# Plain float32 gates and feed-forward with a deeper weight ring, in an eight-core decoder layer

### What is the reference?

```python
def rmsnorm(x, g): return x * rsqrt(mean(x * x) + EPS) * g

z = h @ w_in                                   # h = rmsnorm(x)
a_u, b_h, b_b, b_c, c_uv, d_in, g_in = split(z)
a_out = pool_mix(concat(pool_prev, a_u))       # windows 2/4/8/16
b_out = b_b * causal_dwconv(concat(sconv_prev, b_c * b_h), sconv_w)        # 3 taps
c_u, c_v = split(gelu(c_uv)); c_out = c_u * chunk_spatial_mix(layernorm(c_v))
d_out = silu(layernorm(causal_dwconv(concat(cconv_prev, d_a * sigmoid(d_b)), cconv_w)))  # 31 taps
proj = einsum('blkw,kwd->blkd', [a_out, b_out, c_out, d_out], w_branch)
x = x + sum_k(sigmoid(g_in + b_gate) * proj) @ w_mix_out

m = rmsnorm(mem, norm_mem_g); k = m @ w_xk; v = m @ w_xv   # prompt rows; sample rows use the caches
p = softmax((rmsnorm(x) @ w_xq) @ k.T / 16); x = x + (p @ v) @ w_xo
x = x + square(relu(rmsnorm(x) @ w_ff1)) @ w_ff2
y = rmsnorm(x, norm_f_g)
# outputs: y, new_pool, new_sconv, new_cconv, k, v, c_vn of the sample rows
```

### What does the change do?

- The gates, f1 and f2 are multiplied in plain float32 throughout; the rounded copies and their remainders, the slots for them, and the reductions that added the two halves of a bank are gone from ScalarE, VectorE and GpSimd.
- The ring has six slots, and pairs of weights also go to six further homes while those tiles are not in use: up to 10 homes before the keys, 12 in the feed-forward.
- The key and value caches are loaded as soon as their homes are free. The states go out as one packed store from GpSimd, later in the queue, in place of seven small ones; the keys kept by the core are packed too.
- For keys and values, the two matmuls with the rounded weights become one of 512 columns, and VectorE adds the halves as it empties the bank (ScalarE emptied it before).
- The sample tokens' attention output is computed with the cache as the moving side, one head in each group of 32 columns of the array, and then transposed.
- The first loads are contiguous in HBM; the warm-up has 12 matmuls in place of 8; the last f2 unit takes its residual by a matmul with the identity, and the output leaves in three parts (3, 3 and 2 tiles).

```diff
+Y_TILES = (0, 3, 6, 8)
...
-RING = 4
+RING = 6
...
+def home_table():
+    order = [i % (RING + 4) for i in range(K_PAIR)]
+    order += [(K_PAIR + j) % RING for j in range(F1_PAIR - K_PAIR)]
+    at = (order[-1] + 1) % RING
+    last = [HOME_KEYS, HOME_KC] + [(at + j) % RING for j in range(RING)] + [HOME_MEM, HOME_MEM + 1, HOME_VALS, HOME_VC]
+    return order + [last[j % HOMES] for j in range(N_PAIRS - F1_PAIR)]
...
         @block.sync
         def _(sp):
+            def home_is_free(i):
+                if BEFORE[i] is not None:
+                    for j in range(2):
+                        sp.wait_ge(*has_left(2 * BEFORE[i] + j))
+                if i < F1_PAIR or BEFORE[i] is not None and BEFORE[i] >= F1_PAIR:
+                    return
+                if HOME_OF[i] == HOME_KEYS:
+                    sp.wait_ge(scored, 1)
+                    sp.wait_ge(keys_packed, 1)
+                if HOME_OF[i] == HOME_KC:
+                    sp.wait_ge(*is_done(("ss", 0)))
+                if HOME_OF[i] == HOME_VALS:
+                    sp.wait_ge(v_stored, 16)
+                    sp.wait_ge(*is_done(("o", KT - 1)))
+                if HOME_OF[i] == HOME_VC:
+                    sp.wait_ge(*is_done(("sv", 0)))
+                if HOME_OF[i] >= HOME_MEM:
+                    sp.wait_ge(*is_done(("v", KT - 1)))
...
-                    for j in range(2):
-                        sp.wait_ge(*has_left(2 * (i - RING) + j))
-                sp.dma_start(ring[:, i % RING, :], weights_d[i]).then_inc(ring_in[i % RING], 16)
...
             for j, x_half_in in enumerate((x_in, x_in2)):
                 rows, tiles = slice(j * half, (j + 1) * half), slice(j * half * P, (j + 1) * half * P)
-                sp.dma_start(x[:, rows, :], x_d[:, rows, :]).then_inc(x_half_in, 16)
-                sp.dma_start(ring[:, 0, tiles], weights_d[0, :, tiles]).then_inc(first_in[j], 16)
-            sp.dma_start(ring[:, 0, panel_width:], weights_d[0, :, panel_width:]).then_inc(ring_in[0], 16)
+                sp.dma_start(x[:, rows, :], x_d[j]).then_inc(x_half_in, 16)
+                sp.dma_start(ring[:, 0, tiles], first_d[j]).then_inc(first_in[j], 16)
...
                 pair(i)
                 if i == 2:
                     sp.dma_start(cols[:, KT:], cols_d[:, KT:]).then_inc(cols_in, 16)
-                if i == RING:
+                if i == 3:
                     sp.dma_start(mem_in, mem_d).then_inc(mem_got, 16)
-                if i == RING + 1:
+                if i == 7:
                     sp.dma_start(mats[:, :], mats_d).then_inc(mats_in, 16)
                 if i == PANEL_OF["p", 0] // 2:
-                    sp.wait_ge(*is_done(("g", BRANCHES * KT - 1)))
-                    sp.dma_start(k_cache[:, :, :], kc_d).then_inc(kc_in, 16)
-                    sp.dma_start(v_cache[:, :, :], vc_d).then_inc(vc_in, 16)
-                    sp.wait_ge(*is_out(("a", CT - 1)))
-                    sp.wait_ge(*is_out(("bc", CT - 1)))
-                    sp.wait_ge(d_in_ready, CT)
-                    sp.wait_ge(states_set, 1)
-                    for out, ext, hist in ((pool_d, a_ext, POOL_H), (sconv_d, b_ext, SCONV_H),
-                                           (cconv_d, d_ext, CCONV_H)):
-                        end = ext_width(hist)
-                        sp.dma_start(out[:, 0], ext[:, :, TOK:TOK + hist]).then_inc(outs, 16)
-                        sp.dma_start(out[:, 1], ext[:, :, end - hist:end]).then_inc(outs, 16)
-                    sp.wait_ge(vn_ready, CT)
-                    sp.dma_start(sgu_v_d, cv[:, :, TOK:T]).then_inc(outs, 16)
-                if i == PANEL_OF["mix", 0] // 2:
-                    for m in range(KT):
-                        sp.wait_ge(*is_out(("k", m)))
-                    sp.dma_start(k_d, keys[:, :, 0:OWN_MEM]).then_inc(kv_stored, 16)
-                if i == PANEL_OF["f1", 0] // 2:
-                    for u in range(KT // 2):
+                    for place_at, cache, cache_d, got in ((HOME_KC, k_cache, kc_d, kc_in), (HOME_VC, v_cache, vc_d, vc_in)):
+                        for j in range(2):
+                            sp.wait_ge(*has_left(2 * LAST_IN[place_at] + j))
+                        sp.dma_start(cache[:, :, :], cache_d).then_inc(got, 16)
+                if i == PANEL_OF["v", V_EARLY] // 2:
+                    sp.wait_ge(states_packed, 1)
+                    sp.dma_start(states_d, states).then_inc(outs, 16)
+                    sp.wait_ge(keys_packed, 1)
+                    sp.dma_start(k_d, keys_own).then_inc(outs, 16)
+                if i == F1_PAIR + RING + 1:
+                    for u in range(0, KT, 2):
                         sp.wait_ge(*is_out(("v", u)))
-                    sp.dma_start(v_d, vals[0:OWN_MEM, 0, :]).then_inc(kv_stored, 16)
-            for j in range(Y_PARTS):
-                sp.wait_ge(*((y_ready, j + 1) if j < Y_PARTS - 1 else (y_last, 1)))
+                    sp.dma_start(v_d, vals[0:OWN_MEM, 0, :]).then_inc(v_stored, 16)
+            for j in (0, 2):
+                sp.wait_ge(y_ready, j + 1)
                 sp.dma_start(y_d[:, y_part(j), :], h[:, y_part(j), 0:T]).then_inc(outs, 16)
-            sp.wait_ge(outs, 16 * (7 + Y_PARTS))
+            sp.wait_ge(outs, 16 * 5)
...
-            def split_panel(j, of, pair, first, last):
...
-            after_gate = {1: c_var, 6: c_turn, 9: c_mix, 19: d_mean, 26: d_variance}
+            after_gate = {4: c_var, 9: c_turn, 12: c_mix, 20: d_mean, 26: d_variance}
             for i in range(BRANCHES * KT):
-                if i < G_EARLY:
-                    unit("g", i, tokens(HALO), T)
-                else:
-                    if i == G_EARLY:
-                        pe.wait_ge(h_lo, 2)
-                    split_unit("g", i, lambda k: h_pair[:, k, :, :])
+                unit("g", i, tokens(HALO), T)
...
-                out = bank(("k", m))[:, 0:N_MEM]
+                out = bank(("k", m))
+                both = out.rearrange("p (s t) -> p s t", s=2)
                 hi, lo = memory_weights(m)
                 for k in range(KT):
-                    mm(out, hi[:, k, :], mem_hi[:, k, :], start=k == 0, stop=False)
-                    mm(out, hi[:, k, :], mem_lo[:, k, :], start=False, stop=False)
-                    ins = mm(out, lo[:, k, :], mem_hi[:, k, :], start=False, stop=k == KT - 1)
+                    mm(both, hi[:, k, :], mem_pair[:, :, k, :], start=k == 0, stop=False)
+                    ins = mm(out[:, 0:N_MEM], lo[:, k, :], mem_hi[:, k, :], start=False, stop=k == KT - 1)
...
+                free(of)
                 if mt == 0:
-                    free(("v", u))
                     pe.wait_ge(kv_hi, KT + 2 * u + 2)
...
                 for k in range(KT):
-                    mm(out, mem_hi[:, k, rows], hi[:, :, k, :], start=k == 0, stop=False)
-                    mm(out, mem_hi[:, k, rows], lo[:, :, k, :], start=False, stop=False)
-                    ins = mm(out, mem_lo[:, k, rows], hi[:, :, k, :], start=False, stop=k == KT - 1)
-                if mt == MT - 1:
-                    ins.then_inc(unit_done, 1)
+                    mm(both, mem_hi[:, k, rows], w[:, :, :, k, :], start=k == 0, stop=False)
+                    ins = mm(both[:, 0], mem_lo[:, k, rows], w[:, 0, :, k, :], start=False, stop=k == KT - 1)
...
+            values_part(3, 0)
...
             pe.wait_ge(vc_in, 16)
             pe.wait_ge(*is_out(("st", 0)))
+            for hd in range(HEADS):
+                rows = slice(32 * hd, 32 * hd + 32)
+                for mt in range(MT):
+                    ins = mm(bank(("sv", 0))[rows, 0:HEAD_DIM], probs_s_t[:, mt, rows],
+                             v_cache[:, mt, HEAD_DIM * hd:HEAD_DIM * (hd + 1)], start=mt == 0, stop=mt == MT - 1)
+            ins.then_inc(unit_done, 1)
+            values_part(3, 1)
+            free(("sv_t", 0))
+            pe.wait_ge(*is_out(("sv", 0)))
+            for j in range(2):
+                ins = turn(bank(("sv_t", 0))[:, j * P:(j + 1) * P], sv[:, j * P:(j + 1) * P], ident)
+            ins.then_inc(unit_done, 1)
...
+                    ins = mm(bank(("o", m))[:, 0:TOK], vals[:, mt, m * P:(m + 1) * P], probs_t[:, MT * hd + mt, :],
+                             start=mt == 0, stop=mt == MT - 1)
...
+                unit("f1", n, gained_x2 if n == 0 else lambda k: x3[:, k, :], T)
...
-            free(("f2", m))
-            pe.wait_ge(hid_scaled, FT)
-            for j in range(4):
-                w = panel("f2", 4 * m + j)
-                for k in range(KT):
-                    n = KT * j + k
-                    ins = mm(bank(("f2", m))[:, 0:T], w[:, k, :], hidden[:, n, :], start=n == 0, stop=n == FT - 1)
-            ins.then_inc(unit_done, 1)
+                            pe.wait_ge(hid_scaled, n + 1)
+                        if m == KT - 1 and n == 0:
+                            mm(bank(("f2", m))[:, 0:T], ident, x2[:, m, :], start=True, stop=False)
```

(172 more changed lines are left out.)

215 lines of the change are left out of this document (63 added, 152 removed).

### Where does the old version spend its time?

One profiled execution on the slowest core, in us unless ns is written; L12 is line 12 of the kernel. 1 busy time (PEld: TensorE's weight loads), 2 busy tenths in 40 slices (PEclk: granted clock), 3 DMA queues, 4 the chain that ended last, 5 costly groups with the idle time before them and its releaser, 6 DMA issues.

```text
span 477.2 us, 9531 instructions; the slowest of 8 cores (467.1 to 477.2 us)
## 1 busy us (share of the span) xinstructions
PE 434.3 (91%) x3250; PEld 428.6 (90%) x3250; DVE 269.0 (56%) x474; ACT 173.4 (36%) x305; POOL 142.5 (30%) x177
## 2 busy tenths in 40 slices
PE   6998998999999956999999999999998988888882
PEld 6997998998999956999999899999998988888882
DVE  3453999699876311233122510358999876685622
ACT  2122122655767400011123612245666544434301
POOL 0007660004240010332100000115767477793300
PEclk8999999999999985888888888888889888897887
DMA  7999986869878999878925530668877676554201
GB/s 203 328 330 322 289 284 216 278 221 309 295 273 270 101 40 294 279 228 264 317 96 189 210 135 1 214 239 233 306 262 253 194 247 236 213 178 176 89 0 47
DMA packets 20605, 103.31 MB, mean 217 GB/s; under 512 B 6576, under 2 KB 7728, under 8 KB 8400
## 3 DMA queue, kind: packets, MB, share of 16 engines
q1 hardware_dynamic: 20416, 102.72, 71.0%
q10 hardware_dynamic: 144, 0.00, 0.0%
HBM read 101.69 MB, written 1.03 MB: 215 GB/s over the span
## 4 chain that ended last, share of the span: by engine, by line
PE 62%; DVE 13%; DMA 11%; issue 7%; SPq 4%; ACT 2%; DVEq 0%; ACTq 0%
PE ps L441 22%; PE ps L503 15%; DMA ring<-weights 11%; PE ps L611 7%; PE ps L508 6%; DVE w_split L988 5%; SPq L398 2%; DVE conv L1024 2%; PE ps L585 2%; PE ps L586 2%; PE ps L587 2%; PE ps L736 2%; SPq L397 1%; DVE big L1117 1%; ACT w_split L769 1%
## 5 line engine op out<-in xcount | busy, mean ns | idle before, releaser
L769 ACT ACTIVATE w_split<-ring 128x1024 fp32r<-128x1024 f32 x76 | 80.3, 1057 | 64.6 <-PE ps L503 59.8
L441 PE MATMUL ps<-h,ring 128*128 128x136 f32 (+2 forms) x704 | 87.3, 286 | 2.7 <-DMA ring<-weights 2.3
L441 PEld LDWEIGHTS ps<-h,ring 128*128 128x128 f32 x704 | 86.2, 195 | 3.3 <-issue 3.2
L988 DVE TENSOR_TENSOR w_split<-ring,w_split 128x1024 fp32r<-128x1024 f32 x57 | 77.3, 1376 | 0.0
L1308 POOL TENSOR_TENSOR w_split<-ring,w_split 128x1024 fp32r<-128x1024 f32 x19 | 46.8, 2462 | 82.1 <-ACT w_split L769 81.9
L508 PE MATMUL ps<-hid_pair,w_split 128*128 128x136 f32 x224 | 55.4, 252 | 11.3 <-DVE w_split L988 11.3
L503 PE MATMUL ps<-hid_pair,w_split 128*128 128x272 f32 x224 | 65.3, 382 | 0.0
L508 PEld LDWEIGHTS ps<-hid_pair,w_split 128*128 128x128 f32 x224 | 49.9, 225 | 12.6 <-issue 12.5
L503 PE MATMUL ps<-x_pair,w_split 128*128 128x272 f32 x224 | 58.7, 356 | 1.9 <-DVE w_split L988 1.9
L508 PE MATMUL ps<-x_pair,w_split 128*128 128x136 f32 x224 | 50.0, 244 | 0.0
L503 PEld LDWEIGHTS ps<-hid_pair,w_split 128*128 128x128 f32 x224 | 49.2, 222 | 0.1
(11 more groups left out here) (192 smaller groups left out, 737.2 us busy)
## 6 DMA issues: line engine op xcount, KB each, us to landing
ring<-weights SPq DMA_DIRECT2D x91, 1024.0 KB, 6.4
mats_s<-mats SPq DMA_DIRECT2D x1, 1150.0 KB, 14.5
big<-mem SPq DMA_DIRECT2D x1, 1024.0 KB, 13.4
k_cache_s<-k_cache SPq DMA_DIRECT2D x1, 1024.0 KB, 10.2
v_cache_s<-v_cache SPq DMA_DIRECT2D x1, 1024.0 KB, 20.1
x_in<-x SPq DMA_DIRECT2D x2, 332.0 KB, 5.2
y<-h SPq DMA_DIRECT2D x4, 136.0 KB
ring<-weights SPq DMA_DIRECT2D x2, 256.0 KB, 6.5
```

Of the source, the lines that this page charges most:

```text
L441: ins = mm(bank((n, i))[:, 0:width], w[:, k, :], rhs(k), start=k == 0, stop=k == KT - 1)
L769: f(part_of(j, 0), raw(SPLIT[j]), ACT.Copy).then_inc(split_hi, 1)
L988: v.tensor_tensor(part_of(j, 1), raw(SPLIT[j]), part_of(j, 0).bitcast(F32), ALU.subtract).then_inc(split_lo[j % SLOTS], 1)
```

### How long did it take before?

| | |
|---|---|
| time, median of three runs | 481.96 us (478.05 to 489.67) |
| span of the profiled execution (no time of its own is recorded beside it) | 477.2 us; cores 467.1 to 477.2 us |
| TensorE busy (matmul) | 434.3 us, 91% |
| VectorE, ScalarE, GpSimd busy | 269.0, 173.4, 142.5 us |
| read from HBM by the core | 101.69 MB, 215 GB/s over the span |

### Faster or slower?

New time over old: 0.8354, so faster.

| | before | after |
|---|---|---|
| time, median of four | 482.08 us (478.05 to 489.67) | 398.10 us (397.87 to 398.26) |
| ratio, 95% interval | | 0.8354 (0.8315 to 0.8393), faster |
| span of the profiled execution (its own time) | 477.2 us (not recorded) | 396.5 us (398.02 us) |
| TensorE busy | 434.3 us, 91% | 385.9 us, 97% |
| VectorE, ScalarE, GpSimd busy | 269.0, 173.4, 142.5 us | 154.4, 88.5, 64.1 us |

In some executions, of any of these kernels, two or more cores are granted 0.81 of the clock for some 160 us, and they end later; ratios leave out executions in which the dies differ.

The account below looks back on a forecast made before the run. TensorE, busy 91% of the span, was taken to bound the kernel where the change acts. 482 - 12 - 3 - 14 - 5 = 448 us, with 5 more counted for a fuller clock, gave 443 us, range 425 to 460.

Parts of the forecast that it names:

- the plain feed-forward panel: Feed-forward: a plain panel priced at 2.25 us, from a stretch at 0.81 clock; 1.85 us at the full clock.
- the low clock of the middle stages: Stretch after 294 us at 0.81 clock: kept; full clock in part of the feed-forward, 25 us at most, counted as 5.
- the feeding of the split feed-forward panels: Feed-forward after 314.5 us: 63 split panels at 2.43 us become plain ones at 2.25 us, minus 12 us.
- the hole before the branch projections: Before the branch projections: 10.5 us wait for weights plus some 4 us of low-clock restart nearly all removed, minus 14 us.
- The smaller terms: Split removed from 20 gate panels, about 3 us; key and value pass, decode values and shorter end, about 5 us.
- The rival to slower: First 150 us: denser work brings 0.81 clock, and the hole stays as VectorE empties key banks; about 493 us, chance 0.02.

Follow-up runs that it names:

- held: Changed kernel with TensorE held about 9 us before the branch projections (409.29 to 435.03 us, undisturbed ratio 0.8915) or, in another kernel, after the first f1 panel (410.66 us).

### Why was the prediction wrong?

443 us was predicted, in a range of 425 to 460, and 398.1 us was measured. The direction and the places were right. Two steps failed: the plain feed-forward panel was priced at the low clock, and the low clock of the middle stages had no term at all. In what follows the stages of both kernels are those of the slowest core of each profile, unless another core is named.

- **The main cause of the gain is the feeding of the split feed-forward panels, and it was mis-sized.** The prediction had 12 us for it (63 panels at 2.43 us, plain ones at 2.25). The stage fell by 35.9 us, from 153.4 to 117.5. With plain float32 in f1 and f2 alone, and the ring and the small stores as before, it fell to 117.2 us, on cores at the full clock. The prediction saw that feeding was the cost, but priced the plain panel by a row of a stretch at a clock of 0.81; at the full clock it is 1.85 us, 25 us less over 63 panels, and of those it counted 5. All 25 would have made 37 us, beside the 35.9 measured. Most of it lay in f2: from 382.7 us to 460.4 us its 28 split panels took 2.78 us each.
- **What the feeding cost.** On TensorE a split panel with everything ready takes 1.92 us and a plain one 1.85, both at the full clock, so the split had nothing to gain there. But each split panel needed ScalarE's rounding (1.06 us) and then a subtraction on VectorE (1.22 us, and up to 3.4 beside one of GpSimd) or on GpSimd (2.4 us). In the profile before TensorE waited for them 8 times in this stage, 13.2 us in all, and the granted clock then fell to half, seven times, 27.3 us in all, which is 13.7 us of clock lost. With 7 us lost to 38.6 us at a clock of 0.81, and 2 us in the panels themselves, that makes the 35.9 us (the clock's shares are estimates from these lengths). The prediction named the restart at a low clock for the hole before the branch projections, but not for these small waits. In f2 it is not that VectorE was full (51.9 of 85.0 us): rounding, subtraction and matmul follow each other there, and every few panels TensorE stood at the end of that chain.
- **The 0.81 clock was no cost of its own in this stage.** In an execution of the split kernel with the states in one packed store, and no 0.81 on any core, the same 63 panels took 143.9 us on its fastest core and 161.3 on its slowest, against 144.8 to 153.4 before. f1, where the 0.81 had been, took 68.3 to 76.8 us without it and 67.2 to 69.8 us with it. With 0.81, TensorE waited 1.9 to 3.6 us in f1 and was at half the clock for at most 3.4 us; without it, it waited 5.7 to 6.5 us and was at half for 3.4 to 20.5 us.
- **The low clock of the middle was taken as given.** The prediction kept 0.81 for the middle and most of the feed-forward. The changed kernel ran all eight cores at 0.994 to 0.998, with TensorE busy 97% of the span. From the branch projections to the first f1 panel, 10.3 + 3.4 + about 4.4 = 18.1 us of the difference are the clock: 77.9 against 67.6 us and 20.2 against 16.8 us with the same instructions at the full clock, and 46.8 - 29.7 less the 12.7 us of the hole. This was no term of the sum. Nor is it shown to be the change's doing: on a second chip two of four executions of the changed kernel had a pair of cores at a mean clock of 0.92 and took 421.8 and 423.5 us. In executions where no core of the kernel before had a mean clock below 0.93 (four, on two chips) it took 457.0 to 465.9 us; the changed kernel took 397.9 to 398.4 us where all its cores kept 0.994 or more. So about 59 to 68 us of the 84 are the change's by themselves.
- **The hole before the branch projections: right.** 14 us was predicted. Putting the small stores and late caches back into the changed kernel brought waits of 10.4 to 13.2 us and 12.7 to 15.4 us in all by core; its time grew by 17 to 20 us. The cost was 12.7 us on the core that waited 10.4 us, nearest to the 10.5 us of the kernel before. The packed store alone, with the ring of four, already removed it: 29.7 to 30.7 us for the projections, so the deeper ring is not what did it.
- **The smaller terms: too small.** 3 us for the gates and 5 for the rest were estimates. The stages up to the keys fell by 7.1 us together. The keys fell by 0.8, mixing to attention output by 3.9 (67.6 to 63.7 us, both at the full clock), output projection and first f1 panel by 0.1 and the end by 1.9, which is 6.7 us: 13.8 us in all, in place of 8. Which of the smaller edits gave which part was not measured.
- **The sum.** 35.9 + 18.1 + 12.7 + 7.1 + 6.7 = 80.5 us, of the 80.7 between the spans.
- **The rival to slower** (the low clock in the first 150 us, the hole staying) did not come. The low clock did begin at 43 us on two cores of the kernel with the plain feed-forward alone, so half of it was possible; VectorE emptied the key banks without a wait of TensorE.

### What carries over to other kernels?

Price what replaces a stage by rows at the clock that it may run at, and ask of each low-clock stretch whether the stage in it would be faster at all: one bound by its feeders is not, while its replacement is. Price a wait of TensorE with its restart: here 13.2 us of small waits took 13.7 us of clock with them. Splitting a matmul to save TensorE time pays only if it is shorter there and three other engines keep up: here it was neither, with 1.92 us against 1.85 when all was ready, and 2.43 us on average. Small strided stores in front of weights in one queue held the transfers at 31 GB/s and TensorE for 10 to 13 us once the ring ran dry; one store that packed them, later in the queue, left no wait of that kind.

### What did the runs show of the hardware?

No run ties the stretch at 13/16 of the clock to a hole in TensorE's work, and dense work alone did not bring it either. It was there for 160 to 164 us on all eight cores in the profile before, and for 160 us, from 43 to 203 us, on cores 0 and 1 of the kernel with the plain feed-forward, beside six cores without it and with the same instructions; it ended while TensorE was busy. The Trainium skill, "TensorE: Matmul & The Clock Gate", section "Seeing it yourself", tells of a limiter that takes a whole die to 13/16 once three of its cores run dense matmuls, and holds it while the load lasts. The level agrees (0.81); the rest does not here: eight dense cores kept a mean clock of 0.994 or more in six of eight executions of the changed kernel, in the other two only cores 2 and 3 fell below it, and in both profiles that show the stretch it ended under load. The measurement decides.

What makes it likelier stays open. On the two chips where kernels ran beside each other, two or more cores were below a mean clock of 0.93 in 20 of 28 executions of kernels with split panels (before, packed store alone, plain feed-forward alone), and in 7 of 17 of kernels in plain float32 (changed kernel, small stores back, held). The halved clock after the split kernels' waits lowers the mean too, and nothing here isolates the cause.
